# Conditioning blocks placed between the inverse updates of a chunked DeltaNet, in place of behind each level and in the chain of states

## Chip, cores and metric

The kernel runs on eight cores of one Trainium2 chip, as one program with different data. Cores 0 to 6 each work on a part of the 512 latent tokens, core 7 on the 128 context tokens. The time is the device time of the slowest core in microseconds (us); lower is better.

## What is computed

One inference step of a two-layer hybrid backbone. What matters here is the first layer's mixer, a gated DeltaNet over chunks of 64 tokens in both directions, and the conditioning `mod = silu(cond) @ w_ada + b_ada`, which is needed in parts: two parts before the mixer, the rest of layer 0 before its residual adds, the half of layer 1 much later.

```python
mod = jax.nn.silu(cond) @ w_ada[layer] + b_ada[layer]
shift1, scale1, gate1, shift2, scale2, gate2 = jnp.split(mod[:, None, :], N_MOD, axis=-1)
...
m = jnp.where(strict, jnp.einsum("bhncd,bhnsd->bhncs", kb, k) * decay, 0.0)
a = m + jnp.eye(CHUNK, dtype=f32)
u = lax.linalg.triangular_solve(a, vb, left_side=True, lower=True, unit_diagonal=True)
w = lax.linalg.triangular_solve(a, kb * jnp.exp(gc)[..., None], left_side=True,
                                lower=True, unit_diagonal=True)
...
def step(s, inp):
    qg_i, kg_i, u_i, w_i, attn_i, gl_i = inp
    v_new = u_i - jnp.einsum("bhcd,bhde->bhce", w_i, s)
    ...
    s = s * gl_i[..., None, None] + jnp.einsum("bhcd,bhce->bhde", kg_i, v_new)
    return s, o_i
```

## The kernel before

Every core holds four tiles of 128 tokens: its own and three others, whose states it needs for the chain that leads to its own start state. The triangular systems are kept as five batches (two for the own tile, one for each direction, and one for each other tile), of four heads each. Their inverses are built by doubling in levels: seven for the two own batches, six for the others. So levels 0 to 5 have five live batches and level 6 has two.

In a level l from 1 on, TensorE makes for each batch the product z of the masked system `gsys` and the inverse so far `xsys` (`products`, L660), then for each batch the product dx of `tsys` and the copied z (L660), then for each batch the transpose t of the new inverse (L543). In between ScalarE copies z and t out of PSUM, GpSimd masks the system for the next level (L1161), and VectorE subtracts dx from `xsys` (the update, L1451). TensorE waits for the update of batch b before it transposes batch b, and it works through its program in order. Behind the transposes stand pieces of work that are put there by the table `AFTER`: a projection of the own tile (cg behind level 0, hx behind level 1, bg behind level 3, gate behind level 4, L587 and L596), the transposes of the values behind level 1, and the product of keys and queries with the sums of squares (kq, qss) behind level 2. VectorE does its part of these pieces (`after_level`) at the start of the level that follows.

The conditioning is computed as 96 blocks. A block is a row tile of `w_ada` of 128 x 1024 values (512 KB) that SP loads into a ring of four slots, `ada_ring` (L454), and one VectorE instruction that multiplies it by `cond` and sums along the row (L1245, output `junk`). `ada(n)` puts the next n blocks into VectorE's program. Each waits until its block has landed, and what stands behind it on VectorE waits with it. SP loads a block into a slot as soon as the block four before it has been summed.

Where the blocks stand is set by a table of numbers: 43 ahead of the levels, `ADA_LEVEL[l]` behind the updates of level l (0 to 4), then all but the last `ADA_LATE` behind level 6, `ADA_CHAIN[j]` behind step j of the chain of states, `ADA_OWN` behind the own right sides, and the rest at the end of the mixer. The first half of the conditioning must be summed before `mod` is used for the first row (L1464).

SP's program is one queue (SPq). Beside the blocks it loads the mixer's weights in pairs of 1 MB (`mix_load`, L462) into a ring of four units. A pair waits until TensorE has used the pair two before it, which for the later pairs is a projection behind a level. `ahead` sets how many blocks are issued before each pair, and takes these counts from `ADA_LEVEL`. So a block that stands behind a pair in SP's program is issued only after the pair.

Behind the levels TensorE makes the right sides uw (L700) and from them the matrices A and the offsets B of the chain (L709, L660); VectorE forms `amat` (L1478) and `bmat` (L1489) from them. The chain has six steps with one product and one update (`cur`, L1497) for each direction. Then the own tile's products follow, the output projection (L776), and the first residual add.

VectorE's part of the levels reads:

```python
for b in live:
    ...
    V.tensor_tensor(xsys[:, b], base, p, ALU.subtract).then_inc(read_sem(n), 1)
    if l == 0:
        V.tensor_tensor(tsys[:, b], every(ident), gsys[:, b], ALU.subtract).then_inc(s_t1, 1)
if l == 0:
    after_level("q")
if l < OTHER_LEVELS - 1:
    ada(ADA_LEVEL[l])
```

Of the kernel before, what the change touches and what calls it, by code (L numbers as in the profile page):

```python
# [31 lines left out]
NBATCH = 2 + OTHERS  # L32
# [4 lines left out]
OWN_LEVELS, OTHER_LEVELS = 7, 6  # L37
# [40 lines left out]
def batch_levels(b):  # L78
    return OWN_LEVELS if b < 2 else OTHER_LEVELS
# [93 lines left out]

USES = plan_banks()

ADA_KEYS, ADA_CONV, ADA_VALUES, ADA_DECAY, ADA_GRAM, ADA_LEVEL = 9, 1, 4, 3, 3, (4, 9, 6, 9, 6)
ADA_LATE, ADA_CHAIN, ADA_OWN = 12, (1, 1, 1, 1, 1, 1), 3

ADA_ORDER = [i for half in range(2) for s in (0, KD) for i in range(s + 4 * half, s + 4 * half + 4)] + list(range(2 * KD, ADA_BLOCKS))

# [16 lines left out]
def build(nc, t):  # L197
    ctx = ExitStack()
    with ctx:
# [6 lines left out]
        def heads(ap):  # L206
            return ap.rearrange("p (h e) -> p h e", h=NH)
# [211 lines left out]
        def emptied(name):  # L419

            bank, n = USES[name]
            return s_read[bank], n + 1
# [4 lines left out]
        def read_sem(name):  # L427
            return s_read[USES[name][0]]
# [792 lines left out]
        def _(dve):  # L1221
# [6 lines left out]
            def every(ap, n=NH):  # L1228
                return ap.unsqueeze(1).to_broadcast([P, n, P])

            def ready(name):
                dve.wait_ge(*filled(name))
                return bank_of(name)
# [3 lines left out]
            def ada(n):  # L1237

                nonlocal ada_n
                for _ in range(min(n, ADA_BLOCKS - ada_n)):  # L1240
                    dve.wait_ge(s_rowl[ada_n % ROW_SLOTS], 16 * (ada_n // ROW_SLOTS + 1))
                    if ada_n:
                        dve.wait_ge(s_ada, ada_n)
                    b = ADA_ORDER[ada_n]
                    V.scalar_tensor_tensor(out=junk[:], in0=ada_ring[:, ada_n % ROW_SLOTS], scalar=1.0, in1=cond[:],  # L1245
                                           op0=ALU.mult, op1=ALU.mult, accum_out=mod[:, b:b + 1]).then_inc(s_ada, 1)
                    ada_n += 1
# [191 lines left out]
            for l in range(OWN_LEVELS):  # L1439
                live = [b for b in range(NBATCH) if l < batch_levels(b)]  # L1440
                for n in AFTER.get(l - 1, ()):
                    after_level(n)
                for b in live:
                    n = ("dx", l, b) if l else ("t", 0, b)
                    base = xsys[:, b] if l else every(ident)
                    p = heads(ready(n))
                    if l > 1:
                        dve.wait_ge(*emptied(("dx", l - 1, b)))
                    elif l:
                        dve.wait_ge(*emptied(("t", 0, b)))  # L1450
                    V.tensor_tensor(xsys[:, b], base, p, ALU.subtract).then_inc(read_sem(n), 1)  # L1451
                    if l == 0:
                        V.tensor_tensor(tsys[:, b], every(ident), gsys[:, b], ALU.subtract).then_inc(s_t1, 1)
                if l == 0:
                    after_level("q")
                if l < OTHER_LEVELS - 1:
                    ada(ADA_LEVEL[l])


            layer_blocks = ADA_BLOCKS // 2  # L1460
# [319 lines left out]
```

## Time and profile before

| what | value |
|---|---|
| time, median of 3 runs | 598.64 us (593.33 to 598.93) |
| profiled execution, span of the slowest core (core 1) | 612.0 us |
| span of the other cores | 588.6 to 611.8 us |
| TensorE busy over the span | 523.7 us (86%) |
| VectorE busy over the span | 401.9 us (66%) |
| conditioning blocks, 96 | 128.8 us busy, 43.1 us idle ahead of them |
| mean rate of the DMA queues | 241 GB/s |

The page gives no time of the profiled execution beside its span, so the span stands for it; it is 13.4 us above the median of the timed runs. Busy shares are means over stages with different limits. What a change in one stage is worth is read from that stage, from what ends last there. Clocks are shares of TensorE's full speed of 2.4 GHz.

### The profile page before, as it was taken

How to read it: one execution, taken by the hardware profiler on the slowest of the kernel's cores; microseconds unless marked ns; L12 is line 12 of the kernel's file. 1: busy time of each engine (PE TensorE's matmuls, PEld its weight loads, DVE VectorE, ACT ScalarE, POOL GpSimd, SP SyncE). 2: the span in 40 equal slices, each digit the busy share in tenths (PEclk: the TensorE clock that was granted, in tenths of full speed). 3: DMA queues.
4: the chain of work that ended last, by engine and by line, in shares of the span. 5: the costliest groups of instructions: out<-in, count | busy, mean ns of one | idle time of the engine just before them, and what ended most of it. 6: DMA issues, size and time to landing. Idle time of an engine off the chain costs nothing.

```text
span 612.0 us, 6678 instructions; the slowest of 8 cores (588.6 to 612.0 us)
## 1 busy us (share of the span) xinstructions
PE 523.7 (86%) x2350; PEld 384.0 (63%) x2350; DVE 401.9 (66%) x673; ACT 232.1 (38%) x376; POOL 101.1 (17%) x78
## 2 busy tenths in 40 slices
PE   0049999859999899997895699999985899999995
PEld 0044565439999898896682577675635677666661
DVE  0555498986968986969989657575347556456423
ACT  2522116042151423230034746555263654454412
POOL 0000004003333676357100100102100000100000
PEclk9989979777888888887999599999997788888887
DMA  8799998871899949765369999999994199798500
GB/s 241 253 285 292 343 289 274 260 232 51 267 272 287 284 135 324 233 204 164 94 194 299 328 301 345 334 320 321 296 289 160 60 302 303 238 303 276 168 0 34
DMA packets 28112, 147.69 MB, mean 241 GB/s; under 512 B 3120, under 2 KB 3120, under 8 KB 16816
## 3 DMA queue, kind: packets, MB, share of 16 engines
q1 hardware_dynamic: 28080, 147.27, 77.2%
q8 instruction: 19, 0.31, 0.2%
q14 instruction: 13, 0.11, 0.1%
HBM read 146.21 MB, written 1.05 MB: 241 GB/s over the span
## 4 chain that ended last, share of the span: by engine, by line
PE 54%; DVE 21%; DMA 15%; issue 6%; ACT 3%; SPq 1%; DVEq 0%; ACTq 0%
PE ps L819 14%; DMA ada_ring<-in_w_rows 10%; DVE junk L1245 8%; PE ps L793 7%; PE ps L795 7%; PE ps L794 7%; PE ps L660 6%; PE ps L543 3%; PE ps L587 3%; DMA cols<-in_cols 2%; PE ps L720 2%; DMA ring<-in_w_ffn 2%; PE ps L596 1%; DVE xsys L1369 1%; DVE amat L1478 1%
## 5 line engine op out<-in xcount | busy, mean ns | idle before, releaser
L1245 DVE SCALAR_TENSOR_TENSOR junk<-ada_ring,cond 128x1024 bf16<-128x1024 f32 x96 | 128.8, 1342 | 43.1 <-DMA ada_ring<-in_w_rows 32.2
L1559 DVE TENSOR_TENSOR w_lo<-ring,w_hi 128x2048 fp32r<-128x2048 f32 x44 | 98.9, 2288 | 24.8 <-ACT w_hi L1040 24.8
L819 PE MATMUL ps<-ring,hid 128*128 128x512 f32 x176 | 87.4, 646 | 0.0
L793 PE MATMUL ps<-w_hi,h_hi 128*128 128x512 f32 x176 | 81.3, 462 | 6.0 <-DVE h_lo L1577 6.0
L1040 ACT ACTIVATE w_hi<-ring 128x2048 fp32r<-128x2048 f32 x44 | 81.4, 1899 | 7.3 <-DVE junk L1245 5.1
L795 PE MATMUL ps<-w_hi,h_lo 128*128 128x512 f32 x176 | 73.7, 419 | 0.0
L794 PE MATMUL ps<-w_lo,h_hi 128*128 128x512 f32 x176 | 73.7, 419 | 0.0
L819 PEld LDWEIGHTS ps<-ring,hid 128*128 128x128 f32 x176 | 35.1, 206 | 40.0 <-issue 39.9
L1588 DVE SCALAR_TENSOR_TENSOR convd<-ps,cols,convd 128x127 f32<-128x127 f32 x44 | 13.3, 345 | 69.6 <-ACT convd L1092 69.6
L1161 POOL TENSOR_TENSOR gsys<-msys,lmask 128x512 f32<-128x512 f32 x32 | 38.7, 1231 | 89.3 <-PE ps L660 44.6
L793 PEld LDWEIGHTS ps<-w_hi,h_hi 128*128 128x128 f32 x176 | 36.6, 208 | 18.3 <-issue 10.7
L543 PE MATMUL ps<-const,xn 128*128 128x128 f32 x28 | 7.3, 384 | 43.9 <-ACT x_in L880 31.8
L1084 ACT ACTIVATE gusb<-ps 128x512 f32<-128x512 f32 x22 | 13.1, 596 | 81.4 <-PE ps L795 81.4
L794 PEld LDWEIGHTS ps<-w_lo,h_hi 128*128 128x128 f32 x176 | 36.7, 209 | 11.1 <-issue 4.1
L795 PEld LDWEIGHTS ps<-w_hi,h_lo 128*128 128x128 f32 x176 | 36.4, 207 | 7.9
L559 PE MATMUL ps<-hT,mix_ring 128*128 128x512 f32 x64 | 30.2, 635 | 6.8 <-ACTq L889 6.8
L587 PE MATMUL ps<-hT,mix_ring 128*128 128x128 f32 x256 | 34.8, 308 | 0.0
L587 PEld LDWEIGHTS ps<-hT,mix_ring 128*128 128x128 f32 x256 | 34.5, 223 | 0.0
L543 PEld LDWEIGHTS ps<-const,xn 128*128 128x128 f32 x28 | 5.2, 203 | 45.6 <-issue 31.8
L660 PE MATMUL ps<-gsys,tsys 128*128 128x128 f32 x216 | 30.1, 308 | 1.8 <-DVEq L1424 1.8
L577 PE MATMUL ps<-hT,mix_ring 128*128 128x512 f32 x64 | 30.7, 638 | 0.0
L660 PEld LDWEIGHTS ps<-gsys,tsys 128*128 128x128 f32 x216 | 29.4, 223 | 2.0 <-issue 2.0
(224 smaller groups left out, 753.6 us busy)
## 6 DMA issues: line engine op xcount, KB each, us to landing
ring<-in_w_ffn SPq DMA_DIRECT2D x67, 1024.0 KB, 9.0
ada_ring<-in_w_rows SPq DMA_DIRECT2D x96, 512.0 KB, 6.1
mix_ring<-in_w_mix SPq DMA_DIRECT2D x18, 1024.0 KB, 10.7
x_in<-in_x SPq DMA_DIRECT2D x1, 1536.0 KB, 11.6
pe_row<-in_pe_row SPq DMA_DIRECT2D x1, 1024.0 KB, 14.6
lmask<-in_lmask SPq DMA_DIRECT2D x1, 1024.0 KB, 9.8
const<-in_const SPq DMA_DIRECT2D x1, 640.0 KB, 19.1
cond<-in_cond SPq DMA_DIRECT2D x1, 512.0 KB, 3.7
```

Of the source, the lines that this page charges most:

```text
L543: last = nc.tensor.transpose(out[:, P * j:P * (j + 1)], b, ident)
L577: last = nc.tensor.matmul(out, w[k // 4][:, k % 4, P * h:P * (h + 1)], hT[:, k], start=k == 0, stop=k == KD - 1)
L587: last = nc.tensor.matmul(out[:, P * h:P * (h + 1)], w[k // 4][:, k % 4, P * h:P * (h + 1)], hT[:, k, 0:P], start=k == 0, stop=k == KD - 1)
L660: last = nc.tensor.matmul(out[:, P * h:P * (h + 1)], lhs[:, h], rhs[:, h], start=True, stop=True)
L793: nc.tensor.matmul(out, hi, w_high, start=first, stop=False)
L794: nc.tensor.matmul(out, hi, w_low, start=False, stop=False)
L795: return nc.tensor.matmul(out, lo, w_high, start=False, stop=stop)
L819: last = nc.tensor.matmul(out, hid[:, j % 3, f], w[:, f, 512 * i:512 * (i + 1)], start=j == 0 and f == 0, stop=j == GROUPS - 1 and f == 1)
L1040: nc.scalar.activation(w_hi[:, HI_ORDER[v % HI_SLOTS]], ring[:, i % FFN_SLOTS], ACT.Copy).then_inc(s_whi, 1)
L1161: nc.gpsimd.tensor_tensor(gsys[:, b], msys[:, b], every(lmask[:, mask_at(l, b)]), ALU.mult).then_inc(s_g, 1)
L1245: V.scalar_tensor_tensor(out=junk[:], in0=ada_ring[:, ada_n % ROW_SLOTS], scalar=1.0, in1=cond[:], op0=ALU.mult, op1=ALU.mult, accum_out=m ...
L1559: V.tensor_tensor(w_lo[:, i % FFN_SLOTS], ring[:, i % FFN_SLOTS], w_hi[:, HI_ORDER[v % HI_SLOTS]].bitcast(F32), ALU.subtract).then_inc(s_w ...
```

## The change

The table of numbers is written in two parts: `ADA_BETWEEN[l]` blocks stand behind every single update of level l, `ADA_AFTER[l]` behind the last one. `ADA_LEVEL` is now their total for a level: 4, 10, 9, 10, 9, 5, 2 in place of 4, 9, 6, 9, 6. The levels take 49 blocks in place of 34, so that none is left for the place behind level 6 (7 before); four stand in the chain (6 before), none behind the own right sides (3 before), and none at the end (3 before).

```diff
-ADA_KEYS, ADA_CONV, ADA_VALUES, ADA_DECAY, ADA_GRAM, ADA_LEVEL = 9, 1, 4, 3, 3, (4, 9, 6, 9, 6)
-ADA_LATE, ADA_CHAIN, ADA_OWN = 12, (1, 1, 1, 1, 1, 1), 3
+ADA_KEYS, ADA_CONV, ADA_VALUES, ADA_DECAY, ADA_GRAM = 9, 1, 4, 3, 3
+
+ADA_AFTER, ADA_BETWEEN = (4, 5, 4, 5, 4, 0, 0), (0, 1, 1, 1, 1, 1, 1)
+ADA_LEVEL = tuple(a + b * (NBATCH if l < OTHER_LEVELS else 2) for l, (a, b) in enumerate(zip(ADA_AFTER, ADA_BETWEEN)))
+ADA_LATE, ADA_CHAIN, ADA_OWN = 4, (1, 1, 1, 1, 0, 0), 0
...
                     if l == 0:
                         V.tensor_tensor(tsys[:, b], every(ident), gsys[:, b], ALU.subtract).then_inc(s_t1, 1)
+                    ada(ADA_BETWEEN[l])
                 if l == 0:
                     after_level("q")
-                if l < OTHER_LEVELS - 1:
-                    ada(ADA_LEVEL[l])
+                ada(ADA_AFTER[l])
```

VectorE's program before, from the updates of level 1 to the blocks of level 2 (`junk` is a conditioning block, `xsys` an update; `cgf` and `yT` belong to the short convolution of hx):

```order
L1451 TENSOR_TENSOR xsys<-xsys,ps 128x512 x5
L1245 SCALAR_TENSOR_TENSOR junk,mod<-ada_ring,cond 128x1024 x9
L1402 TENSOR_TENSOR cgf<-ps,cgf 128x512
L1406 TENSOR_SCALAR yT<-cgf,cols 128x128 x4
L1304 SCALAR_TENSOR_TENSOR yT<-cgf,cols,yT 128x127 x4
L1308 SCALAR_TENSOR_TENSOR yT<-cgf,cols,yT 128x127 x4
L1451 TENSOR_TENSOR xsys<-xsys,ps 128x512 x5
L1245 SCALAR_TENSOR_TENSOR junk,mod<-ada_ring,cond 128x1024 x6
```
The same place now, from the fourth update of level 1 to the first block of level 2 (lines are three higher, so L1454 is the update and L1248 the block):

```order
L1454 TENSOR_TENSOR xsys<-xsys,ps 128x512
L1248 SCALAR_TENSOR_TENSOR junk,mod<-ada_ring,cond 128x1024
L1454 TENSOR_TENSOR xsys<-xsys,ps 128x512
L1248 SCALAR_TENSOR_TENSOR junk,mod<-ada_ring,cond 128x1024 x6
L1405 TENSOR_TENSOR cgf<-ps,cgf 128x512
L1409 TENSOR_SCALAR yT<-cgf,cols 128x128 x4
L1307 SCALAR_TENSOR_TENSOR yT<-cgf,cols,yT 128x127 x4
L1311 SCALAR_TENSOR_TENSOR yT<-cgf,cols,yT 128x127 x4
L1454 TENSOR_TENSOR xsys<-xsys,ps 128x512
L1248 SCALAR_TENSOR_TENSOR junk,mod<-ada_ring,cond 128x1024
```
One block now stands between any two updates of level 1, and six stand behind the last; in level 2 the blocks are placed alike.

VectorE's program before, from the sigmoid of the gate at the start of level 5 to the first `amat` (the seven updates are five of level 5 and two of level 6):

```order
L1431 TENSOR_SCALAR xn<-xn 128x512
L1433 RECIPROCAL xn<-xn 128x512
L1435 TENSOR_TENSOR xn<-ps,xn 128x512
L1437 TENSOR_TENSOR xn<-xn,cols 128x512
L1451 TENSOR_TENSOR xsys<-xsys,ps 128x512 x7
L1245 SCALAR_TENSOR_TENSOR junk,mod<-ada_ring,cond 128x1024 x7
L1464 TENSOR_TENSOR mod<-mod,cols 128x32
L1467 SCALAR_TENSOR_TENSOR fold<-mod,cols 128x8
L1478 SCALAR_TENSOR_TENSOR amat<-const,gates,ps 128x128 x8
```
The same place now, from the last update of level 5 on:

```order
L1454 TENSOR_TENSOR xsys<-xsys,ps 128x512
L1248 SCALAR_TENSOR_TENSOR junk,mod<-ada_ring,cond 128x1024
L1454 TENSOR_TENSOR xsys<-xsys,ps 128x512
L1248 SCALAR_TENSOR_TENSOR junk,mod<-ada_ring,cond 128x1024
L1454 TENSOR_TENSOR xsys<-xsys,ps 128x512
L1248 SCALAR_TENSOR_TENSOR junk,mod<-ada_ring,cond 128x1024
L1467 TENSOR_TENSOR mod<-mod,cols 128x32
L1470 SCALAR_TENSOR_TENSOR fold<-mod,cols 128x8
L1481 SCALAR_TENSOR_TENSOR amat<-const,gates,ps 128x128 x8
```
The seven blocks between level 6 and the sums on `mod` are gone, and each update of levels 5 and 6 has one behind it.

SP's program before, from the blocks of level 1 to the end of the conditioning (`mix_ring` is a pair of weight loads):

```order
L454 DMA ada_ring<-in_w_rows 128x1024 x9
L462 DMA mix_ring<-in_w_mix 128x2048 x2
L454 DMA ada_ring<-in_w_rows 128x1024 x15
L462 DMA mix_ring<-in_w_mix 128x2048 x2
L454 DMA ada_ring<-in_w_rows 128x1024 x6
L462 DMA mix_ring<-in_w_mix 128x2048 x2
L454 DMA ada_ring<-in_w_rows 128x1024 x19
```
The same place now:

```order
L457 DMA ada_ring<-in_w_rows 128x1024 x10
L465 DMA mix_ring<-in_w_mix 128x2048 x2
L457 DMA ada_ring<-in_w_rows 128x1024 x19
L465 DMA mix_ring<-in_w_mix 128x2048 x2
L457 DMA ada_ring<-in_w_rows 128x1024 x9
L465 DMA mix_ring<-in_w_mix 128x2048 x2
L457 DMA ada_ring<-in_w_rows 128x1024 x11
```
The pairs stay where they were between the levels: ahead of the first block of levels 1, 2, 4 and 5. Only the number of blocks between them has grown. The programs of TensorE, ScalarE and GpSimd are the same as before.

## Rows read from the trace of the kernel before

**Rows 1.** Stretches, core 1: us, PE, PEld, DVE, ACT, POOL, clock, DMA, GB/s

```profile
168.00:212.00 44.00, 41.61 (x310) 40.69 (x308) 35.89 (x58) 17.49 (x31) 18.96 (x14) 0.81 0.92 279
212.00:266.00 54.00, 53.11 (x352) 48.30 (x353) 39.69 (x53) 14.87 (x26) 29.15 (x23) 0.81 0.78 243
```

**Rows 2.** Chain of waits, core 1: start us, us, what

```profile
281.21 2.14 DVE amat L1478 x8
...
306.60 0.64 DVE junk L1245
...
308.45 5.62 PE ps L660 x48
...
324.56 9.66 DMA ring<-in_w_ffn
```

**Rows 3.** Timeline of VectorE, core 1: start us, us, instruction, [idle before, releaser]

```profile
169.77 0.69 DVE L1451 TENSOR_TENSOR xsys<-xsys,ps 128x512 f32<-128x512 f32 x1 [0.28 <-PE ps L660]
...
176.88 1.23 DVE L1245 SCALAR_TENSOR_TENSOR junk<-ada_ring,cond 128x1024 bf16<-128x1024 f32 x1 [2.15 <-DMA ada_ring<-in_w_rows]
...
190.16 1.22 DVE L1245 SCALAR_TENSOR_TENSOR junk<-ada_ring,cond 128x1024 bf16<-128x1024 f32 x1 [0.40 <-DMA ada_ring<-in_w_rows]
...
191.32 0.69 DVE L1402 TENSOR_TENSOR cgf<-ps,cgf 128x512 f32<-128x512 f32 x1
...
212.90 0.69 DVE L1451 TENSOR_TENSOR xsys<-xsys,ps 128x512 f32<-128x512 f32 x1 [0.21 <-DVE attn L1422]
...
218.06 1.86 DVE L1245 SCALAR_TENSOR_TENSOR junk<-ada_ring,cond 128x1024 bf16<-128x1024 f32 x1
...
242.85 1.46 DVE L1245 SCALAR_TENSOR_TENSOR junk<-ada_ring,cond 128x1024 bf16<-128x1024 f32 x1 [2.88 <-DMA ada_ring<-in_w_rows]
```

**Rows 4.** Timeline of the DMA queue (SPq), core 1

```profile
162.84 0.88 SPq L462 DMA_DIRECT2D mix_ring<-in_w_mix  x2
165.49 20.61 SPq L454 DMA_DIRECT2D ada_ring<-in_w_rows  x9
...
228.60 0.80 SPq L462 DMA_DIRECT2D mix_ring<-in_w_mix  x2
```

**Rows 5.** Timeline of the DMA queue and of VectorE, core 3

```profile
161.77 0.80 SPq L462 DMA_DIRECT2D mix_ring<-in_w_mix  x2
...
173.57 1.88 DVE L1245 SCALAR_TENSOR_TENSOR junk<-ada_ring,cond 128x1024 bf16<-128x1024 f32 x1
```

**Rows 6.** Timeline of TensorE (PE), core 1

```profile
168.49 5.51 PE L660 MATMUL ps<-gsys,tsys 128*128 128x128 f32 x40
...
176.45 2.28 PE L543 MATMUL ps<-const,kvf 128*128 128x128 f32 x16
...
192.43 5.51 PE L660 MATMUL ps<-gsys,tsys 128*128 128x128 f32 x40
199.38 3.14 PE L543 MATMUL ps<-const,xsys 128*128 128x128 f32 x20 [1.45 <-DVE xsys L1451]
202.35 1.24 PE L660 MATMUL ps<-qf,kT 128*128 128x128 f32 x8
...
219.87 8.71 PE L587 MATMUL ps<-hT,mix_ring 128*128 128x128 f32 x64
...
233.73 5.51 PE L660 MATMUL ps<-gsys,tsys 128*128 128x128 f32 x40
...
241.69 8.58 PE L596 MATMUL ps<-mix_ring,hT 128*128 128x512 f32 x16
...
255.43 5.51 PE L660 MATMUL ps<-gsys,tsys 128*128 128x128 f32 x40
...
261.81 2.31 PE L660 MATMUL ps<-xsys,gsys 128*128 128x128 f32 x16
```

**Rows 7.** Busy time by stretch, core 1; columns as in rows 1

```profile
282.00:284.00 2.00, 1.63 (x7) 1.63 (x8) 2.00 (x8) 0.00 (x0) 2.00 (x3) 0.50 0.86 322
...
288.00:290.00 2.00, 2.00 (x17) 1.92 (x16) 2.00 (x5) 0.00 (x0) 0.00 (x0) 1.00 0.00 0
```

## Prediction

> **What bounds the kernel now.** I read the busy time by stretch first, then the chain of waits, then the timelines of TensorE, VectorE and the DMA queue over the inverse levels (168 to 282 us of core 1, the slowest core). A level runs on TensorE as products z, products dx and transposes t, five batches of each, then perhaps a projection. In the levels TensorE is the limit: it is busy 41.61 of 44 us and 53.11 of 54 us [rows 1]. VectorE is at 36 and 40 us in these two stretches, so it has time left, but not at any moment. From the last level on VectorE sets the pace: seven conditioning blocks run one after the other, and the matrices of the chain (amat) begin only at 281.21 [rows 2]. A conditioning block costs 1.23 us when nothing disturbs it and 1.16 us until the next instruction starts (190.16 to 191.32). It takes 1.86 us when GpSimd works beside it (218.06) and 1.46 us beside GpSimd's scaling of states (242.85) [rows 3].
>
> A block also has to have landed. The first block of level 1, number 47 counted from 0, is issued at 165.49 behind the pair of 1 MB weight loads of 162.84 [rows 4] and lands at 176.88, 14.0 us after the pair; VectorE stands for 2.15 us before it. The block behind the pair of 228.60 lands at 242.85, 14.25 us after it [rows 3]. On core 3 the block behind the pair of 161.77 was there by 173.57, that is in at most 11.8 us [rows 5]. Today these waits come after all five updates of a level, while TensorE works on transposes and a projection, so they cost nearly nothing.
>
> **What the change moves.** No work is added and no byte. Before, a level's updates run in a row and 4 to 9 blocks follow. Now one block stands behind every update, in line in front of the next one. TensorE, in its program order, waits for update b before transpose b, and nothing behind the transposes can pass. The transposes start about when the last dx is done, so an update has little slack: what the last update loses, the projection and the next level lose too. SP's order keeps each pair of weight loads ahead of the first block of a level in levels 1, 2, 4 and 5. Such a pair waits for the projection at the end of the level before, so it goes out late and the first block goes out behind it.
>
> I count what TensorE loses at the first instruction behind each level's transposes. A step from update to update is 0.69 (update) + 1.16 (block) = 1.85 us, where dx products come 1.1 us apart (five in 5.51 us [rows 6]).
>
> Level 1. Everything up to the first update (169.77 [rows 3]) is as before, and block 47 still lands at 176.88. So update 1 starts at 176.88 + 1.16 = 178.04, update 4 three steps later at 183.59, and it ends at 184.28. With about 0.6 us for a signal and the last transpose, TensorE goes on at 184.9 instead of 176.45 [rows 6]: **+8.4 us**.
>
> Levels 2 and 4. From the pair's issue to the start of dx pass 5.13 us (228.60 to 233.73 [rows 4, 6]). The first update starts 1.28 us after dx (168.49 to 169.77 [rows 3, 6]) and takes 0.69. So the first block is wanted 7.1 us after the pair. I take its landing at 13.0 us: the rows lie at 11.8 or less, 14.0 and 14.25, and the queue will hold less from before the pair than it did there. VectorE then waits 5.9 us with four updates behind it. Update 1 starts 13.0 - 5.13 + 1.16 = 9.03 us after dx; TensorE goes on 9.03 + 3 steps + 0.69 + 0.6 = 10.3 + 3 steps after dx. In level 2 with steps of 1.85 that is 15.9, against 192.43 to 202.35 = 9.9 before: **+5.9** (a wait of 1.4 us for a late convolution, contained in the 9.9, is gone). In level 4 GpSimd scales states beside the blocks, 1.46 instead of 1.23, so steps are 2.08 and the total 16.6, against 233.73 to 241.69 = 8.0: **+8.6**.
>
> Level 3 has no pair in front. Its first update (212.90 [rows 3]) still waits for the product that VectorE's blocks delay today; five in place of six stand there behind the last update, and I count no gain. GpSimd is busy with right sides, masks and attention in this stretch, so a block takes 1.86 and a step is 1.85 + 0.63 = 2.48. Update 4 starts at 212.90 + 4 x 2.48 = 222.8 and TensorE goes on at 224.1 instead of 219.87: **+4.2**. Without GpSimd beside it that would be +1.7.
>
> Level 5 waits for a pair as well, but TensorE needs only updates 0 and 1 to go on with level 6: 9.03 + 0.69 + 0.6 = 10.3 after dx, against 255.43 to 261.81 = 6.4: **+3.9**. The levels lose 8.4 + 5.9 + 4.2 + 8.6 + 3.9 = **31.0 us**.
>
> Behind the levels. Before, amat starts 281.21 - 261.81 = 19.4 us after the first product of level 6. After, VectorE has from update 1 of level 5 on: three steps of 1.85, then 0.69 and a block, 0.69 and a block, 0.69 and the last block, with GpSimd beside these, and the sums that stay. I get amat 12.9 us after that product, so **-6.5** comes back. Of the six blocks in the chain two go; the block at 306.60 has 0.64 us on the path, and behind the other TensorE's three products of 308.45 set the pace [rows 2]: **-0.6**. The three blocks behind the own states lie beside those products, and the three at the end lie beside a load that lands 9.66 us after 324.56 [rows 2], and which the next norm needs: nothing for all six. If that cover were gone, they would be worth 3 x 1.34 each.
>
> Sum: 31.0 - 6.5 - 0.6 = +23.9 us. Against the profiled execution's own span this gives 612.0 + 23.9 = 635.9; it was 13.4 us longer than the median of the timed runs. Against the median: 598.64 + 23.9 = **622.5 us**.
>
> Bounds. A landing of 11.8 takes 2.2 us off level 1 and 1.2 us off each of levels 2, 4 and 5; a landing of 14.25 adds 1.25 to each of these three. GpSimd's share in level 3 is worth 0 to 2.5. The granted clock is 0.81 in the levels; at 1.00 each of three projections of 8.7 us would be 1.65 us shorter (-5 in all), and falls of the clock cost up to +8 (below). That is +10.6 to +35.6, or 609 to 634.
>
> **The rivals.** First, *the blocks are there in time*: then only the steps count. A chain of 4 x 1.85 in place of 4 x 1.1 is 3.0 us later, less about 1.2 us of slack (four transposes run first, some 2.1 us, and an update ends 0.9 us after its dx): 1.8 in each of levels 1, 2 and 4, 4.2 in level 3, less the 1.4 of the convolution, together 8.2. Less 7.1 given back this is +1.1, or 599.7: no measurable change. For it: core 3 shows no wait for block 47. Against: core 1 waits until 176.88, and a block issued behind a pair was wanted 7.1 us after it in no level before. It decides at a landing of about 7 us.
>
> Second, *late updates cost TensorE nothing*, and only the 7.1 us come back: 591.5, faster. For it: TensorE waits now for VectorE too. Against: its idle time in the levels is 2.4 and 0.9 us [rows 1], so there is nothing to hide them in.
>
> Third, *the block needs only its place in the queue*. 2.62 MB (pair and block) at the 279 GB/s of [rows 1] take 9.4 us, the wait is 2.3 us and each of levels 2, 4 and 5 is 3.6 us cheaper: +13.1, or 612. Against: 14.0 and 14.25 in the rows, though with loads from before still in the queue. The Trainium skill's page "DMA: Bandwidth & Descriptors" (Queues, rings and completion order) says that each DMA engine takes descriptors in ring order; by that rule alone it would be this case.
>
> Fourth, *TensorE's clock falls in its new waits*. Behind the wait for amat the granted clock is 0.50, the lower level of 1.2 GHz, from 282 us and 1.00 at 288 [rows 7]. Some 5 us at 0.50 instead of 0.81 lose 1.9 us; in four levels (1, 2, 4, 5) that is +7.6, or 630, unless the 1.00 that can follow gives part of it back. The Trainium skill's page "TensorE: Matmul & The Clock Gate" (Part 1: The HAM clock gate) says that an idle array falls to the lower level and that activity releases it again; by that rule alone the sum would be this one. The rows keep it a rival: over the idle 1.4 us before 199.38 [rows 6] the clock of the stretch stayed at 0.81 [rows 1].
>
> **How the numbers follow.** The forecast has 0.45, the third rival 0.20, the fourth 0.25, the first 0.07, the second 0.03. The range of 606 to 636 us holds the forecast with its bounds and both rivals on its side; the first two are left out. About 1% (6 us) is what a measurement tells from no change: faster 0.03, same 0.07, slower 0.90.
>
> **What would show it.** In the profile of the changed kernel VectorE should stand for about 6 us for the ring of blocks behind the first update of levels 1, 2, 4 and 5, with TensorE idle 4 to 8 us among the transposes of each; steps of about 1.85 and 2.5 us; amat about 13 us after the first product of level 6, near 305 us. The forecast is wrong if the first block of a level lands within 8 us of its pair, or if TensorE's idle time in the levels stays near 3 us.

## The result and the profile after

The changed kernel takes 621.09 us (median of 4 runs, 614.34 to 631.82) against 598.78 us of the kernel before on the same chip (4 runs, 593.33 to 602.48). The medians differ by 22.3 us; the ratio is 1.035 (95% interval 1.027 to 1.042), or 20.7 us. The forecast was slower by 23.9 us. In some runs of every kernel the cores of one die, or of both, run at a lower clock late in the program and the time is 1 to 7% longer: the ratios, and the runs called comparable below, leave these out, and the experiments are compared first by when TensorE or VectorE reaches certain points of the program (marks), up to the start of the feed-forward layers.

The marks are starts in us, each the median over the eight cores of the profiled execution: the transposes of the values (behind level 1), the product of keys and queries (2), bg (3), gate (4), the first product of level 6, the first `amat`, and the first feed-forward product.

| kernel | values | kq | bg | gate | level 6 | amat | feed-forward |
|---|---|---|---|---|---|---|---|
| before | 177.0 | 201.6 | 220.6 | 241.9 | 262.2 | 281.6 | 344.0 |
| after | 181.5 | 213.8 | 233.6 | 263.2 | 285.4 | 297.8 | 359.0 |
| e1 place only | 184.2 | 215.6 | 236.5 | 265.6 | 284.1 | 302.9 | 364.5 |
| e2 numbers only | 177.9 | 206.6 | 230.4 | 252.9 | 280.3 | 294.2 | 356.8 |
| e3 after, blocks ahead of pairs | 181.0 | 210.1 | 231.2 | 256.0 | 275.9 | 287.8 | 351.4 |
| e4 before, blocks ahead of pairs | 175.0 | 202.6 | 220.2 | 241.6 | 262.4 | 281.7 | 343.9 |
| e5 level 4 only | 177.0 | 201.2 | 219.3 | 250.3 | 268.3 | 287.0 | 349.6 |
| e6 level 4, blocks ahead | 176.6 | 200.8 | 221.3 | 246.4 | 264.9 | 283.6 | 344.9 |
| e7 blocks in gaps | 178.3 | 202.6 | 219.3 | 241.2 | 262.2 | 272.9 | 335.0 |
| e8 after again | 181.6 | 213.6 | 233.9 | 262.5 | 285.2 | 297.0 | 357.6 |
| e9 blocks in gaps again | 177.7 | 202.3 | 221.6 | 243.1 | 262.6 | 274.2 | 339.0 |
| e10 nine behind level 2 | 177.3 | 201.2 | 226.7 | 248.4 | 267.6 | 281.5 | 342.9 |

The rest of this section shows core 3 of the kernel after, its slowest (618.6 us; the other cores 597.8 to 611.0). First the two stretches of [rows 1], same columns (us, PE, PEld, DVE, ACT, POOL, clock, DMA, GB/s):

```profile
168.00:212.00 44.00, 34.64 (x228) 32.62 (x227) 25.13 (x48) 12.17 (x20) 11.23 (x10) 0.73 0.75 241
212.00:266.00 54.00, 44.73 (x283) 42.37 (x281) 35.83 (x52) 12.87 (x23) 33.61 (x24) 0.70 0.71 226
```

TensorE is busy 34.64 of 44 and 44.73 of 54 us, where it was 41.61 and 53.11, and its clock is 0.73 and 0.70 in place of 0.81. VectorE's share falls too. Where the time stands is on VectorE's timeline, first level 1, then level 3, then the first blocks of levels 4 and 5, and `amat`:

```profile
168.65 0.69 DVE L1454 TENSOR_TENSOR xsys<-xsys,ps 128x512 f32<-128x512 f32 x1 [0.29 <-PE ps L663]
173.37 2.02 DVE L1248 SCALAR_TENSOR_TENSOR junk<-ada_ring,cond 128x1024 bf16<-128x1024 f32 x1 [4.03 <-DMA ada_ring<-in_w_rows]
...
175.32 0.67 DVE L1454 TENSOR_TENSOR xsys<-xsys,ps 128x512 f32<-128x512 f32 x1
175.92 1.21 DVE L1248 SCALAR_TENSOR_TENSOR junk<-ada_ring,cond 128x1024 bf16<-128x1024 f32 x1
...
177.06 0.68 DVE L1454 TENSOR_TENSOR xsys<-xsys,ps 128x512 f32<-128x512 f32 x1
...
229.76 0.68 DVE L1454 TENSOR_TENSOR xsys<-xsys,ps 128x512 f32<-128x512 f32 x1
230.36 1.57 DVE L1248 SCALAR_TENSOR_TENSOR junk<-ada_ring,cond 128x1024 bf16<-128x1024 f32 x1
...
231.86 0.68 DVE L1454 TENSOR_TENSOR xsys<-xsys,ps 128x512 f32<-128x512 f32 x1
...
253.80 0.69 DVE L1454 TENSOR_TENSOR xsys<-xsys,ps 128x512 f32<-128x512 f32 x1 [5.08 <-PE ps L663]
261.02 1.52 DVE L1248 SCALAR_TENSOR_TENSOR junk<-ada_ring,cond 128x1024 bf16<-128x1024 f32 x1 [6.53 <-DMA ada_ring<-in_w_rows]
...
285.59 0.69 DVE L1454 TENSOR_TENSOR xsys<-xsys,ps 128x512 f32<-128x512 f32 x1 [0.51 <-PE ps L663]
290.19 1.23 DVE L1248 SCALAR_TENSOR_TENSOR junk<-ada_ring,cond 128x1024 bf16<-128x1024 f32 x1 [3.92 <-DMA ada_ring<-in_w_rows]
...
305.86 2.15 DVE L1481 SCALAR_TENSOR_TENSOR amat<-const,gates,ps 128x128 f32<-128x128 f32 x8 [1.23 <-PE ps L712]
```

The bracket behind a row is the idle time ahead of it: 4.03, 6.53 and 3.92 us behind the first update of levels 1, 4 and 5, each for a row of `w_ada` (level 2: 5.24). In level 1 updates follow each other by 1.74 us (175.32, 177.06); in level 3, with GpSimd's masks beside them, by 2.10 (229.76, 231.86) and the block takes 1.57 in place of 1.21. The pairs of weight loads in front of these blocks, on the queue:

```profile
160.43 0.80 SPq L465 DMA_DIRECT2D mix_ring<-in_w_mix  x2
...
247.39 0.80 SPq L465 DMA_DIRECT2D mix_ring<-in_w_mix  x2
...
279.18 0.80 SPq L465 DMA_DIRECT2D mix_ring<-in_w_mix  x2
```

So the landings are 12.9, 13.6 and 11.0 us behind their pairs (12.3 in level 2). TensorE's timeline over levels 1 and 4, then the first product of level 6:

```profile
167.37 5.51 PE L663 MATMUL ps<-gsys,tsys 128*128 128x128 f32 x40
172.70 0.70 PE L546 MATMUL ps<-const,xsys 128*128 128x128 f32 x4
176.05 1.08 PE L546 MATMUL ps<-const,xsys 128*128 128x128 f32 x4 [2.65 <-DVE xsys L1454]
...
182.19 3.62 PE L546 MATMUL ps<-const,kvf 128*128 128x128 f32 x16
...
257.86 0.70 PE L546 MATMUL ps<-const,xsys 128*128 128x128 f32 x4
263.20 1.12 PE L546 MATMUL ps<-const,xsys 128*128 128x128 f32 x4 [4.64 <-DVE xsys L1454]
...
269.86 9.29 PE L599 MATMUL ps<-mix_ring,hT 128*128 128x512 f32 x16
...
292.94 3.31 PE L663 MATMUL ps<-xsys,gsys 128*128 128x128 f32 x16
```

The first transpose of a level runs on time, and the second waits 2.65 and 4.64 us for its update. With the later ones TensorE is idle 4.6, 6.1, 2.7, 7.0 and 1.7 us among the transposes of levels 1 to 5. The transposes of the values start at 182.19 in place of 176.45 and take 3.62 in place of 2.28 us; the gate's projection starts at 269.86 in place of 241.69 [rows 6]. `amat` begins 305.86 - 292.94 = 12.9 us after the first product of level 6, where it was 19.4. The chain of waits runs through the load of a block into level 5, which the chain of core 1 of before did not:

```profile
280.02 10.14 DMA ada_ring<-in_w_rows
...
290.23 1.11 issue
...
291.42 0.61 DVE xsys L1454
...
292.08 1.07 PE ps L546 x4
```

### The profile page after: what moved, and what is told of

Its sections match the earlier page's. It is cut to its first block, busy times and chain, and to the rows that moved or that the text cites. A ratio compares the mean times of both kernels' runs of the same rounds, so it can differ in the third digit from the quotient of the medians.

```text
span 618.6 us, 6678 instructions; the slowest of 8 cores (597.8 to 618.6 us)
## 1 busy us (share of the span) xinstructions
PE 514.0 (83%) x2350; PEld 379.5 (61%) x2350; DVE 394.0 (64%) x673; ACT 233.2 (38%) x376; POOL 95.3 (15%) x78
## 4 chain that ended last, share of the span: by engine, by line
PE 55%; DMA 18%; DVE 15%; issue 6%; ACT 3%; SPq 1%; DVEq 0%; ACTq 0%
DMA ada_ring<-in_w_rows 14%; PE ps L822 12%; PE ps L796 7%; DVE junk L1248 7%; PE ps L798 7%; PE ps L797 7%; PE ps L663 6%; PE ps L590 4%; PE ps L546 4%; DMA cols<-in_cols 2%; PE ps L723 2%; DMA ring<-in_w_ffn 1%; PE ps L599 1%; DVE xsys L1454 1%; DVE xsys L1372 1%
## 5 line engine op out<-in xcount | busy, mean ns | idle before, releaser
L1248 DVE SCALAR_TENSOR_TENSOR junk<-ada_ring,cond 128x1024 bf16<-128x1024 f32 x96 | 125.1, 1303 | 57.2 <-DMA ada_ring<-in_w_rows 48.5
L796 PE MATMUL ps<-w_hi,h_hi 128*128 128x512 f32 x176 | 76.8, 436 | 6.0 <-DVE h_lo L1580 6.0
L822 PE MATMUL ps<-ring,hid 128*128 128x512 f32 x176 | 78.8, 592 | 0.0
L798 PE MATMUL ps<-w_hi,h_lo 128*128 128x512 f32 x176 | 70.5, 400 | 0.0
L797 PE MATMUL ps<-w_lo,h_hi 128*128 128x512 f32 x176 | 70.3, 399 | 0.0
L796 PEld LDWEIGHTS ps<-w_hi,h_hi 128*128 128x128 f32 x176 | 34.3, 195 | 18.0 <-issue 10.1
L797 PEld LDWEIGHTS ps<-w_lo,h_hi 128*128 128x128 f32 x176 | 34.3, 195 | 10.1 <-issue 3.3
L546 PE MATMUL ps<-const,xsys 128*128 128x128 f32 x88 | 20.1, 376 | 22.1 <-DVE xsys L1454 22.1
L1087 ACT ACTIVATE gusb<-ps 128x512 f32<-128x512 f32 x22 | 13.1, 596 | 64.8 <-PE ps L798 64.8
L562 PE MATMUL ps<-hT,mix_ring 128*128 128x512 f32 x64 | 29.6, 623 | 6.6 <-ACTq L892 5.6
L663 PE MATMUL ps<-xsys,gsys 128*128 128x128 f32 x216 | 33.1, 327 | 1.5 <-DVE qf L1311 1.5
L663 PEld LDWEIGHTS ps<-xsys,gsys 128*128 128x128 f32 x216 | 32.5, 242 | 2.3 <-issue 2.3
L991 ACT ACTIVATE tsys<-ps 128x512 f32<-128x512 f32 x22 | 13.0, 597 | 52.5 <-PE ps L546 52.5
## 6 DMA issues: line engine op xcount, KB each, us to landing
pe_row<-in_pe_row SPq DMA_DIRECT2D x1, 1024.0 KB, 13.9
const<-in_const SPq DMA_DIRECT2D x1, 640.0 KB, 18.8
```

The costliest lines, as they stand in the source:

```text
L546: last = nc.tensor.transpose(out[:, P * j:P * (j + 1)], b, ident)
L562: last = nc.tensor.matmul(outs[h], w[:, k % 4, P * h:P * (h + 1)], hT[:, k], start=k == 0, stop=k == KD - 1)
L663: last = nc.tensor.matmul(out[:, P * h:P * (h + 1)], lhs[:, h], rhs[:, h], start=True, stop=True)
L796: nc.tensor.matmul(out, hi, w_high, start=first, stop=False)
L797: nc.tensor.matmul(out, hi, w_low, start=False, stop=False)
L798: return nc.tensor.matmul(out, lo, w_high, start=False, stop=stop)
```

## The experiments

**e1, place only.** Before's numbers for the levels, with one block of each level's total placed behind each update.

```diff
-ADA_AFTER, ADA_BETWEEN = (4, 5, 4, 5, 4, 0, 0), (0, 1, 1, 1, 1, 1, 1)
-ADA_LATE, ADA_CHAIN, ADA_OWN = 4, (1, 1, 1, 1, 0, 0), 0
+ADA_AFTER, ADA_BETWEEN = (4, 4, 1, 4, 1, 0, 0), (0, 1, 1, 1, 1, 0, 0)
+ADA_LATE, ADA_CHAIN, ADA_OWN = 12, (1, 1, 1, 1, 1, 1), 3
```

> The kernel before, with its numbers of blocks per level (4, 9, 6, 9, 6), its seven blocks behind level 6, six in the chain, three behind the own right sides and three at the end; only the place is changed: in levels 1 to 4 five of a level's blocks stand behind the five updates, one each. Theory (the place is the loss, since updates now stand behind a block that has to land behind a pair of weight loads): levels 1 to 4 lose 8.4 + 5.9 + 4.2 + 8.6 = 27 us, level 5 nothing, nothing comes back; amat stays about 19 us behind the first product of level 6; about 626 us, ratio 1.045. Rival (the number of blocks moved into the levels is the loss, not the place): no change, 599 us, ratio 1.00.

Three comparable runs took 622.65 to 623.29 us, beside a single one of before, 596.34. The gate comes 23.7 us later, where 27 were expected, level 6 284.1 - 262.2 = 21.9 us later and `amat` 21.3, as nothing is given back behind the levels (18.75 us from level 6 to `amat`). The place of the blocks alone makes the kernel slower.

**e2, numbers only.** After's totals, all of them behind the last update of a level.

```diff
-ADA_AFTER, ADA_BETWEEN = (4, 5, 4, 5, 4, 0, 0), (0, 1, 1, 1, 1, 1, 1)
+ADA_AFTER, ADA_BETWEEN = (4, 10, 9, 10, 9, 5, 2), (0, 0, 0, 0, 0, 0, 0)
```

> The changed kernel's numbers (4, 10, 9, 10, 9, 5, 2 in the levels, four in the chain, none later), but all of a level's blocks behind its last update, as before the change. Theory: TensorE waits for no update among the transposes (under 3 us in all in place of 22); longer runs of blocks make the first update of levels 3, 5 and 6 late by some 5 us each, and amat is no longer late behind level 6, so about 603 us (598 to 610), ratio 1.00 to 1.02. Rival (the number is the loss): as the changed kernel, 621 us, ratio 1.035.

`amat` comes 12.6 us later than before, and three runs took 621.67 to 623.39 us. The 603 us expected were missed: more blocks behind the last update are not harmless. TensorE's timeline (core 1) names what was late, in level 3 (first before, then here) and in level 5:

```profile
212.89 4.52 PE L660 MATMUL ps<-gsys,tsys 128*128 128x128 f32 x32 [1.84 <-DVEq L1424]
```

```profile
218.85 6.27 PE L663 MATMUL ps<-gsys,tsys 128*128 128x128 f32 x32 [6.09 <-DVEq L1427]
...
270.38 5.26 PE L663 MATMUL ps<-gsys,tsys 128*128 128x128 f32 x24 [4.96 <-DVE xn L1438]
```

It stands 6.09 us until VectorE has read the bank of kq (DVEq L1427, behind the `attn` products, which now stand behind nine blocks of level 2), and 4.96 us for the gate's product (`xn` L1438, behind nine blocks of level 4). Before, the first of these waits was 1.84 us on the same core and the second was not there. Among the transposes TensorE waits 6.4 us (median), where under 3 were expected. Not all of the time is due to the order: on cores 0 to 5 the stretch from the first feed-forward product to the end took 255.7 to 259.5 us at a granted clock of 0.91 to 0.93, on cores 6 and 7 250.9 and 249.6 us at 0.95 and 0.96. In the kernel after it takes 249.3 to 250.3 us on every core, at 0.95 to 0.96. So some 7 us go with the clock; why it was lower on these cores is open.

**e3, blocks ahead of the pairs.** The kernel after, with four blocks of levels 1, 2, 4 and 5 issued ahead of the pair that stood in front of them.

```diff
-ahead = (..., at_level[1], at_level[2], at_level[4], at_level[5])
+ahead = (..., at_level[1] + 4, at_level[2] + 4, at_level[4] + 4, at_level[5] + 4)
```

> The changed kernel with one edit: SP issues the first four blocks of levels 1, 2, 4 and 5 ahead of the pair of weight loads that stood in front of them. Theory (the wait for a block behind a pair is the larger part, the steps of update and block the smaller): VectorE no longer stands 4 to 6.5 us behind the first update of a level, TensorE's wait among the transposes falls from 22 us to about 8, and with the 7 us given back the time is about 600 us, ratio 1.00 (0.99 to 1.015). Rival (the steps are the loss, whenever the blocks land): 615 to 621 us, ratio 1.03.

Level 6 comes at 275.9, 9.5 us earlier than in the kernel after, and `amat` 10.0 earlier, but still 6.2 later than before. No update waits over 0.5 us for a landing any more; but TensorE still waits 13.1 us for updates (median, the right sides behind level 6 included; 23.2 after), where 8 were expected. Of the 23.2 us by which level 6 is late in the kernel after, 13.7 are left: I had expected the landing to be the larger part, and it is not. None of its nine runs (619.21 to 637.55 us) is comparable, so the 600 us expected were not tested. Level 1 of core 0, VectorE and then TensorE:

```profile
171.69 1.68 DVE L1248 SCALAR_TENSOR_TENSOR junk<-ada_ring,cond 128x1024 bf16<-128x1024 f32 x1
...
173.30 0.68 DVE L1454 TENSOR_TENSOR xsys<-xsys,ps 128x512 f32<-128x512 f32 x1
173.90 1.57 DVE L1248 SCALAR_TENSOR_TENSOR junk<-ada_ring,cond 128x1024 bf16<-128x1024 f32 x1
...
175.40 0.68 DVE L1454 TENSOR_TENSOR xsys<-xsys,ps 128x512 f32<-128x512 f32 x1
...
175.14 1.75 PE L546 MATMUL ps<-const,xsys 128*128 128x128 f32 x12
178.24 0.75 PE L546 MATMUL ps<-const,xsys 128*128 128x128 f32 x4 [1.34 <-DVE xsys L1454]
180.34 0.75 PE L546 MATMUL ps<-const,xsys 128*128 128x128 f32 x4 [1.35 <-DVE xsys L1454]
```

A block that has landed in time meets GpSimd's masks: 1.57 us and steps of 2.10, here and in levels 2 to 4, where a late one takes 1.21 and 1.74. GpSimd's own row shows the other half, here and in level 1 of the kernel after:

```profile
171.13 9.56 POOL L1164 TENSOR_TENSOR gsys<-msys,lmask 128x512 f32<-128x512 f32 x5 [7.94 <-PE ps L663]
```

```profile
168.69 5.62 POOL L1164 TENSOR_TENSOR gsys<-msys,lmask 128x512 f32<-128x512 f32 x5 [7.95 <-PE ps L663]
```

Five masks take 9.56 us beside blocks, 5.62 without them. One mask is 1.12 us alone and one block 1.16: taking turns they would need 2.28, and the step is 2.10. The Trainium skill's page "SBUF — State Buffer" (SBUF: two separate sides) says that a VectorE operation with two SBUF inputs and a GpSimd operation that reads SBUF take a shared pair of ports in turn, each for the whole instruction; by that rule alone the step would be 2.28 us. The measured 2.10 lies 0.18 us under it.

**e4, the queue alone.** The same edit of `ahead` in the kernel before.

> The kernel before with the same edit of SP's order alone, as the control of the run above. Theory: VectorE's waits for blocks in the levels shrink (from 10 us to under 5), but TensorE stood hardly for them, so 596 to 599 us, ratio 0.995 to 1.00. Rival (the order of the loads is worth something by itself, either way: weights late for a projection, or VectorE's time on the path): a change of over 1%.

All marks are within 2 us of before, `amat` at 281.7 and 281.6. So by the marks the order on the queue costs or brings little where no update stands behind a block. The clock was not the same, though: 0.80 on cores 2 and 3, where the stretch from the first dx product of level 1 to level 6 took 94.4 and 95.7 us (before 90.0 to 94.8), but 0.86 to 0.96 on the others, where TensorE was idle up to 13.9 us in it. VectorE's waits for blocks did not shrink as expected (165 to 300 us: median about 9.5 us, 10.1 before). None of its six runs (609.56 to 626.09 us) has the clock of the one comparable run of before, 596.34, so the time settles nothing.

**e5 and e6, level 4 alone.** Before's numbers, one block behind each update of level 4 only (e5); the same with four blocks ahead of that level's pair (e6).

```diff
+ADA_AFTER, ADA_BETWEEN = (4, 9, 6, 9, 1, 0, 0), (0, 0, 0, 0, 1, 0, 0)
+ADA_LATE, ADA_CHAIN, ADA_OWN = 12, (1, 1, 1, 1, 1, 1), 3
...
+ahead = (..., at_level[1], at_level[2], at_level[4] + 4, at_level[5])   # e6 only
```

> One block behind each update in level 4 alone; every count of blocks, and so the whole order of the DMA queue, is that of the kernel before. Theory (late landing plus steps): VectorE stands for 4 to 6 us for the ring behind the first update of level 4, and TensorE reaches the projection of the gate 8.6 us later after the start of dx than before (16.6 in place of 8.0 us). Nothing is given back behind the levels, so amat is 8 to 9 us later and the time about +8. Rival (the blocks are there in time, only steps count): +1.8 to +2.5 us. Rival (a level's loss is made good by the next one): the gate is late by 8 us but amat by less than 3.

> As the run with level 4 alone, but four blocks are issued ahead of the pair of weight loads of level 4. Theory: the wait behind the first update is gone and what is left are steps of 2.0 to 2.1 us beside GpSimd, four of them in place of 4 x 1.1: the gate +2.5 to +3.5 us after dx against the kernel before, so 5 to 6 us less than with level 4 alone, and the time about +3. Rival (the landing is not the cost, the standing behind each update is): the gate stays at about +8.

From bg to gate: 21.3 us before, 31.0 in e5, 25.1 in e6. So level 4 costs 9.7, of which 5.9 go with the landing and 3.8 with the steps (8.9, 5.5 and 3.5 if the stretch is taken on each core first). The landing was worked out as 13.0 - 7.1 = 5.9 us, the steps as 2.7. e5 took 1.015 of before (95% 1.008 to 1.022), some 9 us, as expected; by the marks it is less, `amat` +5.4 us where 8 to 9 were expected. Of e6 one run, 603.59 us, is comparable and lies within before's 595.87 to 604.25, so the +3 expected cannot be told by the time; its `amat` is 2.0 us later. VectorE waits 6.64 us in e5 on core 0 (3.9 to 6.6 over the cores); in e6 TensorE's longest wait among these transposes is 1.35 us on core 0:

```profile
241.61 1.31 DVE L1248 SCALAR_TENSOR_TENSOR junk<-ada_ring,cond 128x1024 bf16<-128x1024 f32 x1 [6.64 <-DMA ada_ring<-in_w_rows]
```

```profile
243.37 0.75 PE L546 MATMUL ps<-const,xsys 128*128 128x128 f32 x4 [1.35 <-DVE xsys L1454]
...
246.04 8.37 PE L599 MATMUL ps<-mix_ring,hT 128*128 128x512 f32 x16
```

TensorE's timeline of e5, core 0, and its busy time over the same stretches:

```profile
237.78 0.70 PE L546 MATMUL ps<-const,xsys 128*128 128x128 f32 x4
243.58 1.12 PE L546 MATMUL ps<-const,xsys 128*128 128x128 f32 x4 [5.10 <-DVE xsys L1454]
...
250.24 8.08 PE L599 MATMUL ps<-mix_ring,hT 128*128 128x512 f32 x16
258.16 4.63 PE L663 MATMUL ps<-xsys,gsys 128*128 128x128 f32 x40
```

```profile
238.00:244.00 6.00, 0.90 (x6) 0.62 (x5) 2.39 (x4) 0.60 (x1) 6.00 (x7) 0.71 0.95 333
244.00:250.00 6.00, 3.60 (x15) 2.40 (x14) 6.00 (x10) 1.79 (x3) 1.85 (x2) 0.50 0.49 178
258.00:267.00 9.00, 9.00 (x81) 8.84 (x80) 7.65 (x8) 3.58 (x6) 2.62 (x2) 1.00 0.86 228
```

TensorE waits 5.10 us and runs the transposes at 0.50; but the products of level 5 then take 4.63 us in place of 5.51, at a clock of 1.00 in place of 0.81. The stretch from gate to level 6 is 2.3 us shorter than before (18.0 against 20.3). A part of the wait is paid back by the clock behind it: all eight cores of this run make the products of level 5 in 4.63 us, where only core 2 of before did.

**e8, the kernel after again**, unchanged, on the chip of e5 to e7.

> The changed kernel as it is, beside the kernel before on the chip of these runs. Theory: 1.027 to 1.042 of the kernel before, as measured; the median over the cores of the start of amat about 16 us later than in the kernel before, and 12 to 13 us behind the first product of level 6. If the ratio is under 1.02 here, the cost depends on the chip more than on the order.

1.033 (95% 1.025 to 1.042), and the marks agree within 1.5 us with the first profile; `amat` comes 11.8 us behind level 6, just under the 12 to 13 expected. The cost is there on both chips.

**e10, nine behind level 2.** The kernel before with three of its blocks from behind level 6 moved behind level 2.

```diff
+ADA_AFTER, ADA_BETWEEN = (4, 9, 9, 9, 6, 0, 0), (0, 0, 0, 0, 0, 0, 0)
+ADA_LATE, ADA_CHAIN, ADA_OWN = 12, (1, 1, 1, 1, 1, 1), 3
```

> The kernel before with three of its seven blocks behind level 6 moved behind the updates of level 2 (nine there in place of six), none between updates. Theory (blocks behind level 2 are on the path, since attn stands behind them and frees the bank for level 3): bg comes 3.5 to 5.6 us later after kq than the 19.0 us of the kernel before, three blocks of 1.16 to 1.86 us; amat begins about 16 us behind the first product of level 6 in place of 19.4, so amat stands within 2.5 us of the kernel before and the time within 1 per cent. Rival (all blocks behind the last update of a level are free): bg as before, amat and time 3.5 us earlier.

From kq to bg: 19.0 us before, 25.5 here, a little over the bound of 5.6 more; on core 0 TensorE waits for the bank of kq:

```profile
215.78 6.31 PE L663 MATMUL ps<-gsys,tsys 128*128 128x128 f32 x32 [7.33 <-DVEq L1427]
```

`amat` begins 13.9 us behind level 6 (about 16 were expected) and at 281.5, and the one comparable run took 598.67 us beside 598.98 and 599.24 of before: what three blocks give back there they had cost in level 3. That bears out the first of the two waits of e2; the second, behind nine blocks of level 4, was not tried alone.

**e7 and e9, blocks in gaps.** No block between updates. Three move ahead of level 0, three behind level 5 and one behind level 6, in place of the seven behind level 6; the last pair goes out behind the blocks of level 5.

```diff
+ADA_AFTER, ADA_BETWEEN = (4, 9, 6, 9, 6, 3, 1), (0, 0, 0, 0, 0, 0, 0)
+ADA_LATE, ADA_CHAIN, ADA_OWN = 12, (1, 1, 1, 1, 1, 1), 3
+ADA_SYSTEM = 3
...
+at_level = [at_gram + ADA_GRAM + ADA_SYSTEM + sum(ADA_LEVEL[:l]) for l in range(len(ADA_LEVEL) + 1)]
+ahead = (..., at_level[1], at_level[2], at_level[4], at_level[5] + 4)
...
             for b in range(NBATCH):
                 system(b)
+            ada(ADA_SYSTEM)
```

> No block between updates. Three blocks move ahead of level 0, where VectorE stands idle for 4.36 us (147.9 to 152.2 on core 1 of the kernel before), three behind the updates of level 5 and one behind those of level 6, none is left behind level 6; the last pair of weight loads goes out behind the blocks of level 5. All other places are those of the kernel before. Theory (the seven blocks behind level 6 are on the path, blocks behind all updates of a level are not): the levels lose nothing, and amat begins 12.4 to 13.5 us after the first product of level 6 in place of 19.4; time about 6 us less, 0.990. Rival (the blocks behind level 5 make the updates of level 6 late, or the three early ones level 0): amat only 0 to 3 us earlier, no measurable change.

> The kernel with blocks in the gaps once more, on another chip and with more rounds. Its first profile had amat 8.7 us earlier than the kernel before (median over the cores, 272.9 in place of 281.6) and the start of the first feed-forward products 9.0 us earlier. Theory: both again within 1.5 us, and the time 1.0 to 1.6 per cent under the kernel before. Rival (the early start only lowers the clock of what follows): marks as before, time within 1 per cent.

By the marks the levels lose nothing (level 6 at 262.2 and 262.6), and `amat` is 8.7 and 7.4 us earlier than before, 10.0 or 11.9 us behind level 6 on every core (12.4 to 13.5 were expected). The levels ran in part at a higher clock, though: the first dx product of level 1 comes 1.4 and 0.8 us later than before and TensorE is idle 6.4 and 3.9 us in place of 3.2 from there to level 6, at 0.89 and 0.86 in place of 0.82. VectorE now waits for TensorE ahead of `amat` (e7, core 2):

```profile
274.69 1.64 DVE L1483 SCALAR_TENSOR_TENSOR amat<-const,gates,ps 128x128 f32<-128x128 f32 x6 [0.98 <-PE ps L713]
```

The comparable runs: 593.49 and 594.13 on the chip of e5 to e8 against 595.87 to 604.25 of before (7 runs, median 598.35), and 589.39 to 594.61 (4 runs, median 592.8) on that of e9 and e10 against 598.98 and 599.24. Every one lies below every one of before on its chip, by about 1%, but an interval was not to be had from so few. The feed-forward mark in e9 missed what was expected (5.0 us earlier, not 9.0): on cores 0, 1, 4 and 5 `amat` to there took 66.3 to 69.1 us at a clock of 0.77 to 0.79, on the others 60.7 to 63.5 at 0.90 to 0.94.

## Why the prediction was right, and where it was not

**The mechanism** stands as forecast: an update that waits in line behind a block makes TensorE late, and nothing behind the transposes can pass. e1 shows that the place costs by itself; e3, and for level 4 e5 and e6, split that cost into landing and steps.

**The terms**, level by level: lateness forecast, measured on the slowest core (core 3 after against core 1 before, as the forecast counted), and by the medians of the cores:

| term | forecast | core 3 | medians |
|---|---|---|---|
| level 1 | +8.4 | +5.7 | +4.5 |
| level 2 | +5.9 | +7.6 | +7.7 |
| level 3 | +4.2 | +4.1 | +0.8 |
| level 4 | +8.6 | +10.7 | +8.3 |
| level 5 | +3.9 | +3.0 | +1.9 |
| behind level 6 | -6.5 | -6.5 | -7.0 |
| amat to feed-forward | -0.6 | +0.6 | -1.2 |

The sum on the slowest core, +25.2, is close to the forecast's 23.9; the medians add up to +15.0 only. The give-back of 6.5 us is met: `amat` at 12.9 us behind level 6 is the figure forecast. Level 1 was sized too large: its block lands 12.9 us after the pair on core 3 (14.0 was taken), and the pair itself goes out 2.4 us earlier (160.43, before 162.84), the dx products only 1.1 (167.37, before 168.49). By the medians the first dx product comes 2.6 us earlier than before, where the program is still the same, so level 1 itself costs about 7 us there. The 4 to 8 us of idle time among the transposes are met in levels 1, 2 and 4, but not in level 5 (1.7).

The profiled spans alone (618.6 and 612.0) would show +6.6. The difference lies behind the marks: from the first feed-forward product to the end core 1 of before took 268.5 us at a clock of 0.87, core 3 of after 249.8 at 0.95. The forecast had set its sum on the median of the runs. Cores of before at 0.95 need 250.2 to 250.9 us there, so with that clock its last core would be core 4, which reaches the feed-forward at 348.4; core 3 of after does at 368.7, 20.3 us later, near the 20.7 of the ratio.

**The step that missed** is to charge the whole lateness to waits, at a clock of 0.81. Core 3 from the first dx product of level 1 to level 6, before and after (us, TensorE busy, clock, DMA share, GB/s):

```profile
167.42:257.45 90.03, 88.63 (x627) 0.82 0.82 267
```

```profile
167.37:292.94 125.57, 103.48 (x626) 0.72 0.71 233
```

TensorE is idle 22.1 us in place of 1.4, and busy 103.5 in place of 88.6: of 35.5 us that this stretch grew, 14.9 are the same products at a lower clock. Against core 1, on which the forecast counted, it grew 32.2 us, 18.8 idle and 13.4 busy, where 31.0 of waits were forecast. The fourth rival is there as well, added to smaller waits, not in place of the forecast. On core 2 it is too (100.8 busy), on the other six not: they are 19.9 to 29.9 us idle, but only 89.9 to 92.5 busy (before 88.6 to 91.3 over all cores). There the clock goes to 1.00 in later dense stretches and gives the loss back, as in e5. The time is that of the slowest core, and so the sum came out nearly right by luck: two errors cancel, waits taken too long and the clock taken as steady. The landing is one reason for the first: 13.0 us were taken in levels 2, 4 and 5, and the 24 landings there have a median of 10.6 (12.3, 13.6 and 11.0 on core 3). The Trainium skill's page "TensorE: Matmul & The Clock Gate" (Part 1: The HAM clock gate) says that an idle array falls to the lower level; the 0.50 in e5 agrees. Which cores get 1.00 afterwards, and why cores 2 and 3 did not in level 5 of the first profile and did in e8, stays open.

**The steps**: 1.85 us forecast without GpSimd, 1.74 measured; 2.48 beside it, 2.10 measured (a block 1.57, where 1.86 of [rows 3] was taken; both stand beside GpSimd's masks, which ran from 214.33 to 220.94 on core 1 of before). The 0.6 us for a signal and the last transpose were 0.96 in level 1 of core 3 (180.55 + 0.68 to 182.19). e3 showed what the forecast had overlooked: the landing hides the masks. Blocks that come in time run beside GpSimd in levels 1 to 4 and in part of level 5, so the first rival (only steps count) was priced too low: 13.1 us of waits are left, not some 8.

**The other rivals.** The second (late updates cost nothing) is refuted by TensorE's idle 22.6 us. The third (9.4 us for a block's place in the queue) is true on some cores: 8.6 to 10.7 us in levels 2, 4 and 5 of cores 0 and 5, against 11.0 to 13.6 on core 3, which is 1.6 to 4.2 us above the 9.4. By the medians its +13.1 us lies nearer to the +15.0 than the forecast does. The Trainium skill's rule of ring order (page "DMA: Bandwidth & Descriptors", Queues, rings and completion order) agrees with the trace as far as order goes: each block landed 1.1 to 2.8 us behind the pair in front of it. What makes the pairs slower on some cores stays open.

**The numbers** were counted at nothing in the levels. e2 and e10 show that they are not free: nine blocks behind level 2 push `attn` past the point where TensorE needs the bank. In the kernel after this does not show: there only five of the nine stand behind the last update, and TensorE waits for that bank 0.12 us at most on any core.

## What to carry to other kernels

Work that fills gaps belongs behind the last instruction that another engine waits for, and only as much of it as fits before the next such instruction; between two of them each piece lengthens every later step (to 1.74 us here, 2.10 beside GpSimd's masks, where the products come 1.1 us apart), and if it waits for a load, the load's wait is added. Before moving such a piece ask when it lands, not only how long it takes. A slack that is found empty (4.36 us ahead of level 0, the time behind level 5) was worth more here than a smoother spread: e7 and e9 are about 1% under before with the same blocks. How much of it each of their moves brings was not measured.

## What the hardware showed that was not expected

A VectorE block and a GpSimd mask slow each other: 1.21 to 1.57 us and 5.62 to 9.56 us for five. A wait of TensorE costs less than its length, or more: after 5 us of idling the clock was 0.50, then 1.00 for the products that followed (4.63 in place of 5.51 us) on all cores of e5; on core 3 of the kernel after it went to 0.50 (3.62 in place of 2.28 us for the transposes of the values) and back only to 0.81. A block of 0.5 MB behind a pair of loads landed 8.6 to 13.6 us after the pair's issue in one and the same run, by core and level.
